# An S5 scan in steps of four, with the lag matrices made on GpSimd and the rotated halves added by VectorE

**Trace summary.** How to read it: one execution, slowest core, us unless ns; L and a number is a source line. 1 busy time by engine, 2 the same in 40 slices (tenths; PEclk the granted TensorE clock), 3 DMA queues, 4 the chain that set the end, 5 groups by cost and what they waited for, 6 DMA issues and landing times.

```text
span 1717.4 us, 21416 instructions
## 1 busy us (share of the span) xinstructions
PE 1635.5 (95%) x8701; PEld 1345.3 (78%) x8701; DVE 1139.6 (66%) x1301; ACT 837.8 (49%) x1121; POOL 173.9 (10%) x283
## 2 busy tenths in 40 slices
PE   7788999998999999999999989999999999899998
PEld 3656798976787889878887868888788888678887
DVE  4788789887978865665547986444754556764554
ACT  3463455537544544454336855344644444753433
POOL 4430101027610300000000100000000000000000
PEclk9868999998999999999999989999999999999999
DMA  9748589862065666545654545555555555245551
GB/s 309 277 152 330 182 315 347 284 236 84 2 232 178 210 223 236 176 155 186 231 189 161 200 150 178 190 196 172 197 176 191 188 185 191 98 171 188 180 196 74
DMA packets 157387, 335.51 MB, mean 195 GB/s; under 512 B 18213, under 2 KB 58637, under 8 KB 156138
## 3 DMA queue, kind: packets, MB, share of 16 engines
q1 hardware_dynamic: 146598, 293.65, 49.9%
q0 software_dynamic: 9696, 37.29, 6.0%
q10 hardware_dynamic: 996, 3.20, 0.5%
HBM read 328.86 MB, written 6.83 MB: 195 GB/s over the span
## 4 chain that ended last, share of the span: by engine, by line
PE 79%; DVE 11%; ACT 4%; issue 3%; DMA 2%; POOL 1%; SPq 1%; DVEq 0%; ACTq 0%
PE ps L689 23%; PE ps L691 23%; PE ps L690 23%; DVE wlo L1893 2%; PE ps L780 2%; ACT whi L1306 1%; PE ps L1130 1%; PE ps L1124 1%; DMA operands<-in_mod_mix_w 1%; PE ps L1131 1%; PE ps L1146 1%; PE ps L1150 1%; PE ps L774 1%; DMA raw<-in_mlp_w 1%; DVE xlo L1898 1%
## 5 line engine op out<-in xcount | busy, mean ns | idle before, releaser
L1893 DVE TENSOR_TENSOR wlo<-raw,whi 128x2048 fp32r<-128x2048 f32 (+2 forms) x247 | 560.7, 2284 | 248.7 <-ACT whi L1306 247.8
L1306 ACT ACTIVATE whi<-raw 128x2048 fp32r<-128x2048 f32 (+2 forms) x244 | 462.3, 1908 | 280.7 <-PE ps L691 208.6
L689 PE MATMUL ps<-whi,xhi 128*128 128x512 f32 (+2 forms) x1052 | 402.5, 383 | 19.1 <-DVE xlo L1898 17.5
L691 PE MATMUL ps<-whi,xlo 128*128 128x512 f32 (+2 forms) x1052 | 398.1, 378 | 0.0
L690 PE MATMUL ps<-wlo,xhi 128*128 128x512 f32 (+2 forms) x1052 | 397.8, 378 | 0.0
L689 PE MATMUL ps<-whi,hhi 128*128 128x512 f32 x736 | 294.5, 400 | 7.3 <-DVE wlo L1893 5.5
L690 PE MATMUL ps<-wlo,hhi 128*128 128x512 f32 x736 | 288.7, 392 | 0.0
L691 PE MATMUL ps<-whi,hlo 128*128 128x512 f32 x736 | 288.4, 392 | 0.0
L689 PEld LDWEIGHTS ps<-whi,xhi 128*128 128x128 f32 x1052 | 200.2, 190 | 57.7 <-DVE xlo L1898 21.2
L691 PEld LDWEIGHTS ps<-whi,xlo 128*128 128x128 f32 x1052 | 200.0, 190 | 36.5
L690 PEld LDWEIGHTS ps<-wlo,xhi 128*128 128x128 f32 x1052 | 200.1, 190 | 34.8
(11 more groups left out here) (400 smaller groups left out, 1656.5 us busy)
## 6 DMA issues: line engine op xcount, KB each, us to landing
raw<-in_mlp_w SPq DMA_DIRECT2D x64, 1024.0 KB, 5.7
raw<-in_ffn_w_gate SPq DMA_DIRECT2D x44, 1024.0 KB, 5.0
raw<-in_ffn_w_up SPq DMA_DIRECT2D x44, 1024.0 KB, 5.1
raw<-in_ffn_w_down SPq DMA_DIRECT2D x44, 1024.0 KB, 4.9
mod<-in_mod_ffn_w POOLq DMA_DIRECT2D x16, 1024.0 KB, 6.2
mod<-in_mod_mix_w POOLq DMA_DIRECT2D x12, 1024.0 KB, 6.4
operands<-in_mod_mix_w SPq DMA_DIRECT2D x8, 1024.0 KB, 8.7
raw<-in_lru_w_in SPq DMA_DIRECT2D x8, 1024.0 KB, 5.1
```

The costliest lines, as they stand in the source:

```text
L689: pe.matmul(o, lh, rh, start=start, stop=False)
L691: return pe.matmul(o, ll, rh, start=False, stop=stop)
L1306: act.activation(whi[:, c % SPL, 0:n], raw[:, c % RAW, 0:n], ACT.Copy).then_inc(hi_done, 1)
L1893: dve.tensor_tensor(wlo[:, c % RAW, 0:n], raw[:, c % RAW, 0:n], whi[:, c % SPL, 0:n].bitcast(F32), ALU.subtract).then_inc(lo_done, 1)
```

**Starting point.**

| what | value |
|---|---|
| time, median of 3 | 1715.4 us (1713.09 to 1719.66) |
| profiled execution | 1719.27 us, its span 1717.4 us |
| PE, DVE, ACT, POOL busy | 95%, 66%, 49%, 10% of the span |
| scan, first input product to last output product | 397.6 to 484.1 us |
| granted TensorE clock, 397 to 410 us; 420 to 480 us | 0.50; 1.00 |
| chain from 374.4 to 387.9 us | GpSimd: step counts and phases of the first two duos |
| mlp0, 320 to 340 us: busy of 20 us | PE 20.00, DVE 19.45, ACT 11.75, POOL 0.71 |
| GpSimd without work | 99.8 to 147.9 us and 152 to 202 us; from 208.6 to 325 us it only starts the fetches of 16 modulation pieces |

**Reference program.**

```python
def s5_mixer(h, w_in, log_dt, a_re, a_im, b_re, b_im, c_re, c_im, d_skip, w_glu, b_glu, w_out):
    u = h @ w_in
    u32 = u.astype(jnp.float32).reshape(B, L, N_GROUPS, GROUP_CH)
    ...
    mag = jnp.exp(lr * dt)
    ab_re = mag * jnp.cos(li * dt)
    ab_im = mag * jnp.sin(li * dt)
    ...
    bu_re = jnp.einsum('blgc,gpc->blgp', u32, bb_re)
    bu_im = jnp.einsum('blgc,gpc->blgp', u32, bb_im)
    ...
    _, _, xr, xi = lax.associative_scan(combine, (a_re_t, a_im_t, bu_re, bu_im), axis=1)
    y = (jnp.einsum('blgp,gcp->blgc', xr, c_re.astype(jnp.float32))
         - jnp.einsum('blgp,gcp->blgc', xi, c_im.astype(jnp.float32)))
    y = y + d_skip.astype(jnp.float32).reshape(N_GROUPS, GROUP_CH) * u32
    ...
    g = jax.nn.gelu(y)
    z = g * jax.nn.sigmoid(g @ w_glu + b_glu)
    return z @ w_out
```

**Change tried.** The scan takes four time steps at once. Tokens are kept in four sets of 64, and the recurrence runs over 64 points for each of 32 group-pairs, in eight rounds (quads) of four. Eight more matrices come into use. Lags two and three are made by GpSimd from lags zero and one, in 16 units for the output side (eight during mla, eight after the start of mlp0) and eight units for the input side (in mlp0, between fetches of modulation pieces); each unit is loaded from DRAM and stored back there. The rotated parts are added by VectorE, which writes the sum into PSUM, and the two identity products go. The products within a set of four steps, made once in mla before, are made in each round by TensorE and copied by ScalarE. Matrices of rounds 4 to 7 are loaded during the scan. The core of the diff:

```diff
-DUOS = PAIRS // 2
+QUADS = PAIRS // 4
+STEP = 4
+K4 = L // STEP
...
-        s5_store = nc.dram_tensor("s5_store", (4, P, 2048), F32, kind="Internal").ap()
+        s5_store = nc.dram_tensor("s5_store", (9, P, 2048), F32, kind="Internal").ap()
+        s5_rows = nc.dram_tensor("s5_rows", (64, P), F32, kind="Internal").ap()
...
-        s5B = mod[:, 0:4096].rearrange("p (j m r n) -> p j m r n", j=2, m=KT, r=2)
-        s5C = operands[:, 4096:8192].rearrange("p (j m r n) -> p j m r n", j=2, m=KT, r=2)
+        s5B = mod[:, 0:4096].rearrange("p (s j r n) -> p s j r n", s=4, j=STEP, r=2)
+        s5C = operands[:, 4096:8192].rearrange("p (s j r n) -> p s j r n", s=4, j=STEP, r=2)
+        s5b0 = wide_row[:, :].rearrange("p (s r n) -> p s r n", s=4, r=2)
+        s5G = mod[:, 6976:7168].rearrange("p (s d c) -> p s d c", s=2, d=3)
...
+        def s5_fetch(eng, part, m0, m1, loaded):
+
+            cols, slots = slice(L * m0, L * m1), slice(m0 % 4, m0 % 4 + m1 - m0)
+            dst, n = (s5B, 4) if part == "B" else (s5C, 0)
+            for j in range(STEP):
+                eng.dma_start(dst[:, slots, j].rearrange("p s r n -> p s (r n)"),
+                              s5_store[n + j, :, cols].rearrange("p (s n) -> p s n", n=L)).then_inc(loaded, 16)
+            if part == "C":
+                eng.dma_start(s5b0[:, slots].rearrange("p s r n -> p s (r n)"),
+                              s5_store[8, :, cols].rearrange("p (s n) -> p s n", n=L)).then_inc(loaded, 16)
...
+                    for m in range(4, QUADS):
+                        sp.wait_ge(bu_ps, m - 3)
+                        if m > 4:
+                            sp.wait_ge(s5_loaded[1], 64 * (m - 4))
+                        s5_fetch(sp, "B", m, m + 1, s5_loaded[1])
+                        sp.wait_ge(x_used, m - 3)
+                        if m > 4:
+                            sp.wait_ge(s5_loaded[2], 80 * (m - 4))
+                        s5_fetch(sp, "C", m, m + 1, s5_loaded[2])
...
-            def same_step():
-
-                pe.wait_ge(s5p_pool, 4)
-                for m in range(KT):
-                    for i in range(4):
-                        a = 32 * i
-                        for r in range(2):
-                            last = pe.matmul(ps[a:a + 32, 6 + m // 4, (m % 4) * P + a:(m % 4) * P + a + 32], b_dg[:, m, r, i, :],
-                                             s5_stage[:, m, r, a:a + 32], start=(r == 0), stop=(r == 1))
...
-                            pe.wait_ge(bu_rot, j - 1)
+                def inputs(j):
+
+                    if j == 0:
+                        pe.wait_ge(s5_loaded[0], 16 * 9)
+                    elif j >= 4:
+                        pe.wait_ge(s5_loaded[1], 64 * (j - 3))
+                    for r in range(2):
+                        for step in range(STEP):
+                            for q in range(4):
+                                a = 32 * q
+                                last = pe.matmul(ps[:, 4 + q, K4 * r:K4 * (r + 1)], s5B[a:a + 32, j % 4, 3 - step, r, :],
+                                                 uT[a:a + 32, j, K4 * step:K4 * (step + 1)], start=(step == 0), stop=(step == 3))
+                    last.then_inc(bu_ps, 1)
+
+                inputs(0)
+                for i in range(QUADS + 1):
+                    if i < QUADS:
+                        pe.wait_ge(bu_rot, i + 1)
+                        if i + 1 < QUADS:
+                            inputs(i + 1)
+                        if i == 0:
+                            pe.wait_ge(modb_out, 16)
+                        if i >= 2:
+                            pe.wait_ge(y_ok, i - 1)
+                        if i >= 4:
+                            pe.wait_ge(s5_loaded[2], 80 * (i - 3))
                         for r in range(2):
-                            for odd in range(2):
-                                for pp in range(2):
-                                    a = 64 * (j % 2) + 32 * pp
-                                    last = pe.matmul(ps[:, bu_bank(j) + pp, r * P:(r + 1) * P], s5B[a:a + 32, odd, m, r, :],
-                                                     uT[a:a + 32, m, odd * P:(odd + 1) * P], start=(odd == 0), stop=(odd == 1))
-                        last.then_inc(bu_ps, 1)
-                    if 0 <= i < DUOS:
-                        pe.wait_ge(bu_rot, i + 1)
-                        s = i % 2
-                        pe.matmul(ps[:, 4 + s, :], ident[:, :], rot_a[:, s, :], start=True, stop=False)
-                        pe.matmul(ps[:, 4 + s, :], ident[:, :], rot_b[:, s, :], start=False, stop=True).then_inc(w_ps, 1)
+                            for q in range(4):
+                                a = 32 * q
+                                last = pe.matmul(ps[a:a + 32, 2 + i % 2, L:L + 96], s5b0[:, i % 4, r, a:a + 32],
+                                                 s5C[:, i % 4, 0:3, r, a:a + 32], start=(r == 0), stop=(r == 1))
+                        last.then_inc(s5p_ps, 1)
                     if i >= 1:
                         e = i - 1
-                        m = e // 2
-                        if e % 2 == 0:
-                            if m == 0:
-                                pe.wait_ge(modb_out, 16)
-                            if m >= 2:
-                                pe.wait_ge(y_ok, m - 1)
-                            pe.matmul(ps[:, 2 + m % 2, 0:P], s5G[:, m, :], uT[:, m, 0:P], start=True, stop=False)
+                        pe.wait_ge(s5t_ok, 13 + e + 1)
+                        for d in range(3):
+                            for q in range(4):
+                                a = 32 * q
+                                pe.matmul(ps[a:a + 32, 2 + e % 2, K4 * d:3 * K4], s5G[a:a + 32, e % 2, d, :], uT[a:a + 32, e, 0:K4 * (3 - d)],
+                                          start=(d == 0), stop=False)
                         pe.wait_ge(x_rot, e + 1)
-                        xs = (xa[:, e % 2, :], xb[:, e % 2, :])
-                        for q, (r, x) in enumerate((r, x) for r in range(2) for x in xs):
-                            for pp in range(2):
-                                a, n = 64 * (e % 2) + 32 * pp, pp * L + r * P
-                                pe.matmul(ps[a:a + 32, 2 + m % 2, 1:P], s5C[:, 0, m, r, a:a + 32], x[:, n:n + P - 1], start=False, stop=(q == 3))
-                        for q, (r, x) in enumerate((r, x) for r in range(2) for x in xs):
-                            for pp in range(2):
-                                a, n = 64 * (e % 2) + 32 * pp, pp * L + r * P
-                                last = pe.matmul(ps[a:a + 32, 2 + m % 2, P:L], s5C[:, 1, m, r, a:a + 32], x[:, n:n + P],
-                                                 start=(q == 0), stop=(q == 3))
+                        terms = [(r, x[:, e % 2, :]) for r in range(2) for x in (xa, xb)]
+                        for step in range(3):
+                            for n, (r, x) in enumerate(terms):
+                                for q in range(4):
+                                    a, k = 32 * q, P * q + K4 * r
+                                    pe.matmul(ps[a:a + 32, 2 + e % 2, K4 * step + 1:K4 * (step + 1)], s5C[:, e % 4, step + 1, r, a:a + 32],
+                                              x[:, k:k + K4 - 1], start=False, stop=(step == 2 and n == 3))
+                        for n, (r, x) in enumerate(terms):
+                            for q in range(4):
+                                a, k = 32 * q, P * q + K4 * r
+                                last = pe.matmul(ps[a:a + 32, 2 + e % 2, 3 * K4:L], s5C[:, e % 4, 0, r, a:a + 32],
+                                                 x[:, k:k + K4], start=(n == 0), stop=(n == 3))
                         last.then_inc(x_used, 1)
...
+                def same_chunk(m):
+
+                    act.wait_ge(s5p_ps, 15 + m)
+                    if m >= 2:
+                        act.wait_ge(x_used, m - 1)
+                    act.activation(s5G[:, m % 2].rearrange("p d c -> p (d c)"), ps[:, 2 + m % 2, L:L + 96], ACT.Copy).then_inc(s5t_ok, 1)
+
+                for i in range(2, QUADS):
+                    if i < QUADS - 1:
                         whole_turns(i + 1)
                     table(i)
                     if i == 2:
                         hi(c + 6)
+                    same_chunk(i - 2)
+                same_chunk(QUADS - 2)
+                same_chunk(QUADS - 1)
...
+            def a2_rows():
+
+                act.wait_ge(s5p_ps, 14)
+                act.activation(a2_row, ps[0:64, 6, 0:P], ACT.Copy).then_inc(s5t_ok, 1)
+                act.wait_ge(s5t_ok, 13)
+                act.dma_start(s5_rows, a2_row).then_inc(s5_kept[1], 16)
+
+            def a2_tables():
+
+                act.wait_ge(s5_kept[1], 32)
+                act.wait_ge(s5_kept[0], S5_C)
+                for ri in range(2):
                     for i in range(4):
-                        a = 32 * i
```

(193 more changed lines are left out.)

94 lines of the change are left out of this document (43 added, 51 removed).

**After the run.** Slower: a run takes 1.9% more time than it did.

The kernel with the change took 1749.4 us, median of 4 (1746.81 to 1751.6), beside 1715.7 us before. The ratio is 1.019, 95% interval 1.0174 to 1.0207: 34 us slower, where 17 us faster (1698 us) was forecast. 1715.7 us is the median of four executions; the 1715.4 us of the table ahead is that of three.

A forecast was written before the change was run, and what follows sets the result against it. TensorE was taken to bound the scan: 6.5 us a round, 52 us in place of 80, 28 saved; less some 4 us for phases and 4 for lag products, net 20, shaded for small products: 1698 us, between 1680 and 1718.

The forecast's parts named there:

- The failed step: First MLP: GpSimd's 24 lag-product units, with transfers out and back, fall in its idle time; some 4 us more.
- so little else shows: First MLP: because TensorE is full there, little beyond some 4 us for the lag products would show.
- The wait that was named: First MLP: VectorE, nearly full, waits there for the last of the GpSimd lag products; within some 4 us more.
- The forecast that the scan gains 28 us: Scan: eight rounds of 6.5 us, 52 us in place of 80, without the identity products; 28 us saved.
- 6.1 forecast: Scan: VectorE's time a round, with output tile, 512-column addition, short scans and settles; about 6.1 us.
- The forecast for the small products on TensorE: Scan: 232 records a round at twice the 14 ns of 32-column products, for 64 columns and more; 6.5 us a round.
- The way to a slower kernel that was named: Scan: inputs at 61 to 68 ns a record, outputs at 54; rounds of 12 us, 1740 us in all; slower given 0.17.
- The forecast for the phases: Before the scan: phases of the first two rounds become 32 shorter GpSimd operations in place of 16; some 4 us more.

**Why the prediction was wrong.**

The main cause of the measured outcome is the making of the lag-two and lag-three matrices on GpSimd: 24 units, each a load from DRAM, four tensor operations and a store. The changed kernel took 1749.4 us; with the making left out, and the scan whole, it took 1715.2 us, no different from the 1715.7 us before (ratio 0.9993, 0.9976 to 1.0011). So it costs 34 us, and nothing else in the change makes up for it. The largest part is the arithmetic: with it alone left out, and every transfer and wait kept, the kernel took 1724.1 us. TensorE was full in the first MLP before. After the change it stood for 28.2 us between 200 us and the start of the phases (1.3 before), and for part of the work behind its stops the granted clock was 1.2 GHz, an estimated 8.4 us more.

**The failed step: the lag products "fall in its idle time", beside a VectorE that waits for the last of them, for "some 4 us more"; TensorE is full, "so little else shows".** They cost 34 us in place of 4. The wait that was named did not come: VectorE went on at 372.63 us, where the last unit has to be there, without standing. GpSimd was idle, but two things that it does or shares were not. It fetches the modulation pieces (weights that VectorE sums up) in program order, and VectorE, up to 19.45 us busy of 20 in the first MLP, takes those pieces between the instructions that feed a full TensorE. And its tensor operations run beside VectorE's. Taken away one after another, in this order (in another order the parts come out otherwise):

- the loads and stores of the units: 8.0 us (1749.4 to 1741.4). With them and the arithmetic together a unit took about 8 us, and the fetch of a piece behind the sixteenth unit started at 232.7 us in place of 202.0; TensorE stood for 14.5 us. With the arithmetic alone the fetch started at 204.5 us, with the transfers alone at 195.4: only both together made it late.
- the load of the coefficient tables, rows repeated over the partitions, which GpSimd waited 15.8 us for: 11.7 us (1741.4 to 1729.7). Taken from the whole kernel it gave back only 2.5 us, not clear of noise, since other delays stood in its place.
- the arithmetic of the eight input-side units, with memsets in its place that hold GpSimd about as long: 11.5 us (1729.7 to 1718.2). VectorE's accumulations over 1,024 columns took 1514 to 1920 ns, by tile, beside the arithmetic and 1279 to 1285 beside the memsets, its operation over 512 columns 1092 and 687 ns. VectorE waited for no piece in either.
- what is left, memsets and the output-side arithmetic: 3.0 us (1718.2 to 1715.2), not clear of noise.

That the operations slow each other shows in these rows by itself.

The Trainium skill, "SBUF — State Buffer", section "Who interferes with whom", states the rule behind it: a VectorE instruction with two SBUF inputs contends with a GpSimd instruction that reads SBUF, not with one that only writes it. The memset run agrees: it only writes, and VectorE's times are those of before. The Trainium skill, same page, section "Summary: rules for kernel authors", says that the second one to issue blocks until the first is through. The rows show VectorE's mean times longer by 0.2 to 0.6 us, and single accumulations of 2.31 us in place of 1.28; they neither prove nor exclude it.

**The forecast that the scan gains 28 us** (eight rounds of 6.5 us in place of sixteen of 5) was twice what came. The scan took 72.3 us in place of 86.5, 14.2 us less. The six middle rounds took 7.1 us each (VectorE's additions start at 451.57 and, six rounds on, at 494.08 us). VectorE's own instructions come to about 5.5 us a round (6.1 forecast), TensorE's to 5.2 us at the full clock, so neither fills the 7.1. The forecast took the busier engine for the pace. The rest is waits of one for the other: VectorE takes an output tile ahead of its scans, and over the whole scan it waited six times, 14.5 us in all, for output products. The sum also counted rounds alone. Filling the pipeline took 14.0 us (first input product 437.6 us to the second addition at 451.57 us) and draining it 15.8 us (494.08 to 509.9 us). Before, the drain took 10.4 us from the start of the last rotation (473.7 to 484.1 us); by the same measure it is 17.3 us after the change (492.6 to 509.9 us). A longer round is longer to fill and drain, and VectorE's split of a weight piece, now in the second round and not the third, waited 3.74 us for ScalarE there. TensorE was also granted half its clock (1.2 GHz) for longer: from 438 to 458 us, where before it was 397 to 410 us, and again for a part of the time from 470 to 480 us (0.70 in the mean) and from 499 to 503 us (0.61), where the scan before had 1.00 from 420 us on. No run isolates what that costs.

**The forecast for the small products on TensorE** (14 ns a record for 32 columns, taken as double for 64, so 6.5 us a round) erred the safe way. At the full clock the 64 records of inputs took 1.94 us, 30 ns each; 128 records of outputs 1.98 us, 15 ns each; a round is 5.2 us. The doubling was about right, but the clock was overlooked: the 14 ns were read where the granted clock was 0.50, as this row of the kernel before shows (stretch, length, busy of PE, PEld, DVE, ACT, POOL, clock, DMA, GB/s).

```profile
96.00:98.20 2.20, 2.20 (x130) 1.88 (x128) 2.17 (x3) 0.00 (x0) 2.12 (x2) 0.50 0.36 136
```

At that clock the 64-column outputs took 27 ns a record too (506.49 to 509.95 us). The way to a slower kernel that was named, input products at 61 to 68 ns and outputs at 54, did not come: those times were of products over 128 columns, and the new ones have 64. The time named for it, 1740 us, was passed, but on another way.

**The forecast for the phases** (some 4 us more) was near: from the step counts to the first input product it is 5.7 us more.

**What came back of the scan's gain** was not forecast and is not settled. With the matrices not made, the scan ended 12 us earlier than before and the kernel 3.8 us earlier in the profiled execution: 8.1 us went behind the scan. In the other five kernels with parts left out it was 5.6 to 8.8 us, in the profiled execution of the whole change 1.7 us. About 4.5 us of it lie in the second MLP, where the same twenty weight loads span 132.0 us in place of 127.5. The traces show two things there. With the matrices not made the granted clock was 0.91 in the first 20 us behind the scan and 0.83 from 532 to 552 us, where the kernel before had 1.00 at both places; by this, an estimated 5.2 us of work were lost. And TensorE waited 2.3 us for VectorE ahead of the second MLP, in a wait that the kernel before does not have. Why the clock fell there is open; no run isolated it.

**What to carry to other kernels.**

An idle engine is not free while its in-order queue feeds a full one, or while it shares a way to SBUF with it: price new work on GpSimd by the next fetch behind it, and by what VectorE does beside it. When a scan is regrouped into fewer, longer rounds, add the fill and the drain to the rounds before comparing sums. Where several delays lie behind one another, take them away in sequence; one alone can look small (2.5 us against 11.7 us for the same wait here). And before a time is carried from one stage to another, look at the granted clock of the stretch that it was read in.

**What the runs showed of the hardware.**

- GpSimd tensor operations and VectorE instructions stretch each other: with the transfers left out, a GpSimd operation over 512 columns took 1.3 us while VectorE waited (259.7 to 262.2 us) and 2.3 to 2.7 us beside its instructions; VectorE's accumulations over 1,024 columns took 1280 ns alone and up to 1920 ns in the mean. GpSimd memsets over 1,024 columns took 1.0 us beside a full VectorE and stretched nothing.
- Of eight transfers of 128 KB that repeat DRAM rows over 32 partitions each, four landed after about 7 us and four after about 15.6 us (longest 16.0) while the DMA engines were nearly full; the 1 MB pieces in the same stretch took 11.2 to 13.6 us.
- Four products with 32 output rows, side by side, went through at 15 ns a record for 64 columns in float32 at a granted clock of 1.00 and at 27 ns near 0.50; four with 32 input rows and 128 output rows at 30 and 58 ns.
- After TensorE had stood from 242.5 us on, the granted clock fell from 1.00 to 0.50 between 247 and 248 us and came back to 1.00 at 261 us, after TensorE had taken up its work at 257 us.
